# Sums of squares over partitions: two single-pass products of a high and a low part for three of five x parts

**Trace summary.** The page is one execution under the profiler, slowest core; times in us unless marked ns, Lnnn a source line. Parts: engine busy times, 40 slices in busy tenths (PEclk is TensorE's granted clock), DMA queues, the critical chain, the costliest instruction groups (busy, mean ns, idle before and its releaser), DMA issues.

```text
span 346.5 us, 6244 instructions; the slowest of 8 cores (344.7 to 346.5 us)
## 1 busy us (share of the span) xinstructions
PE 337.9 (98%) x2512; PEld 320.1 (92%) x2512; DVE 176.2 (51%) x389; ACT 152.9 (44%) x279; POOL 88.8 (26%) x79
## 2 busy tenths in 40 slices
PE   8989999999999999999999999999999999999993
PEld 7989999999999987888888999999999999999992
DVE  1374889999733423444555441166443444434442
ACT  1163665103224824566655003486545455454524
POOL 3020551404332201200000111164444324443220
PEclk9999999999999999999999999999999999999998
DMA  5999999884443205954401999998999999990001
GB/s 148 322 331 328 317 331 323 235 251 129 123 121 123 61 2 135 311 166 168 133 0 35 255 321 307 342 363 279 291 326 314 303 315 335 309 333 13 1 2 61
DMA packets 20765, 74.16 MB, mean 214 GB/s; under 512 B 2304, under 2 KB 2560, under 8 KB 20352
## 3 DMA queue, kind: packets, MB, share of 16 engines
q1 hardware_dynamic: 20592, 73.50, 67.2%
q10 hardware_dynamic: 144, 0.26, 0.2%
HBM read 73.22 MB, written 0.52 MB: 213 GB/s over the span
## 4 chain that ended last, share of the span: by engine, by line
PE 90%; DMA 4%; SPq 2%; ACT 1%; issue 1%; DVE 0%; ACTq 0%
PE psum L1579 25%; PE psum L1326 14%; PE psum L1294 9%; PE psum L1293 9%; PE psum L1295 9%; DMA early_raw<-weights 4%; PE psum L1541 4%; PE psum L1598 3%; PE psum L1604 3%; PE psum L1600 3%; PE psum L1374 2%; PE psum L1511 2%; PE psum L1468 2%; PE psum L1451 1%; PE psum L1498 1%; SPq L685 1%
## 5 line engine op out<-in xcount | busy, mean ns | idle before, releaser
L1579 PEld LDWEIGHTS psum<-hn_normed,raw 128*128 128x128 f32 x672 | 78.3, 190 | 1.7
L1579 PE MATMUL psum<-hn_normed,raw 128*128 128x130 f32 x672 | 78.4, 274 | 0.0
L642 POOL TENSOR_TENSOR slab_lo<-raw,slab_hi 128x768 fp32r<-128x768 f32 x24 | 43.6, 1818 | 66.3 <-ACT slab_hi L931 66.3
L1326 PE MATMUL psum<-xg,raw 128*128 128x130 f32 (+2 forms) x368 | 47.5, 287 | 0.7 <-DMA raw<-weights 0.7
L1326 PEld LDWEIGHTS psum<-xg,raw 128*128 128x128 f32 x368 | 46.0, 196 | 1.3 <-DMA raw<-weights 1.2
L1255 DVE SCALAR_TENSOR_TENSOR acc<-psum,cols,acc 128x128 f32<-128x128 f32 x48 | 16.8, 351 | 46.9 <-ACT acc L962 46.9
L962 ACT ACTIVATE acc<-psum,cols 128x128 f32<-128x128 f32 x48 | 19.3, 453 | 29.7 <-PE psum L1579 29.5
L1293 PE MATMUL psum<-x_hi,wk_hi 128*128 128x256 f32 (+1 forms) x80 | 25.1, 314 | 0.0
L931 ACT ACTIVATE slab_hi<-raw 128x1024 fp32r<-128x1024 f32 x24 | 24.9, 1042 | 0.0
L1295 PE MATMUL psum<-x_hi,wk_lo 128*128 128x256 f32 (+1 forms) x80 | 24.3, 304 | 0.0
L1294 PE MATMUL psum<-x_lo,wk_hi 128*128 128x256 f32 (+1 forms) x80 | 24.3, 304 | 0.0
(11 more groups left out here) (202 smaller groups left out, 664.4 us busy)
## 6 DMA issues: line engine op xcount, KB each, us to landing
raw<-weights SPq DMA_DIRECT2D x114, 512.0 KB, 7.7
early_raw<-weights SPq DMA_DIRECT2D x13, 512.0 KB, 15.2
x_past<-x_past SPq DMA_DIRECT2D x2, 1024.0 KB, 17.1
raw<-weights SPq DMA_DIRECT2D x6, 256.0 KB, 8.3
x_past<-x_past SPq DMA_DIRECT2D x1, 1088.0 KB, 20.1
final_g<-final_norm SPq DMA_DIRECT2D x1, 512.0 KB, 7.1
x_past<-x_past SPq DMA_DIRECT2D x1, 384.0 KB, 11.4
own_block<-x_own SPq DMA_DIRECT2D x1, 324.0 KB, 3.6
```

Source lines behind the costliest of these rows:

```text
L642: e.tensor_tensor(slab_lo[j % SPLITS][:, part], raw_of(("down", j))[:, :, :].rearrange("p k n -> p (k n)")[:, part], slab_hi[j % SPLITS][: ...
L1326: last = e.matmul(psum[:, unit_bank(u), 0:TC - t0], w[:, k, :], xg[:, k, t0:TC], start=k == 0, stop=k == KC - 1)
L1579: last = e.matmul(psum[:, UP_BANKS[j % 3] + which, 0:T], w[:, k, :], normed[:, k, :], start=k == 0, stop=k == KC - 1)
```

**Starting point.**

| what | before |
|---|---|
| time, median of 3 runs | 347.59 us (347.12 to 348.75) |
| the profiled execution: time | 348.3 us |
| its span, slowest core | 346.5 us (all cores 344.7 to 346.5) |
| PE busy | 337.9 us (98%), 2,512 matmuls |
| DVE busy | 176.2 us (51%); 21.50 of the 23 us from 43 to 66 us, 23.78 of the 24 us from 66 to 90 us |
| ACT busy, POOL busy | 152.9 us (44%), 88.8 us (26%) |
| chain that ended last | PE 90%, DMA 4% |
| PE waits in all | DMA of weights 1.3 and 0.7 us, POOL (ones) 1.1, ACT (prob) 0.2 |
| granted clock, core 0 | 0.996 of full; 1.00 from 20 to 120 us |
| L1302, 256 columns, fp32 | two instructions each, mean 378 ns |
| single-pass products of 256 columns in key units | start 0.12 us apart (57.28, 57.40, 57.52 us) |

**Task.**

```python
def rms_norm(x, g):
    x32 = x.astype(jnp.float32)
    y = x32 * lax.rsqrt(jnp.mean(x32 * x32, axis=-1, keepdims=True) + EPS)
    return y.astype(x.dtype) * g

hn = rms_norm(h, norm1[i])              # h: 16 meta tokens + 1024 tokens, 1024 channels
proj = hn @ w_in[i]                     # conv 2*256 | pool 256 | q 512 | k 512 | v 512 | gates 3*1024
...                                     # conv module, pooling, stick-breaking attention
mixed = g[:, :, 0] * y_a + g[:, :, 1] * y_b + g[:, :, 2] * y_c
h = h + mixed @ w_o[i]
h = h + gated_conv_mlp(rms_norm(h, norm2[i]), w_up[i], ffn_dw_w[i], ffn_dw_b[i], w_down[i])
```

**Patch.** For parts 2, 3 and 4 VectorE copies `sq_sum` into an fp32r tile (the high part), waits for it, and subtracts it from `sq_sum` into a second one (the low part). TensorE then does two single-pass products of ones with the high and with the low part, summed in the same bank, in place of one fp32 product. Both tiles lie in the last third of `gate`, so ScalarE's first write of that third (unit 34) waits for the last statistics product.

```diff
+SPLIT_SUMS_FROM = 2
...
+        LATE_GATE = base[0] - size([P, HEADS, T]) - size([P, 3, KC, T]) + 2 * 4 * KC * T
+        sq_sum_hi = place("sq_sum_hi", [P, 512], LATE_GATE, f32r)
+        sq_sum_lo = place("sq_sum_lo", [P, 512], LATE_GATE + size([P, 512]), f32r)
...
@@ ScalarE, unit_evac
                 e.wait_ge(unit_done, u + 1)
+                if name == ("gate", 2 * KC):
+                    e.wait_ge(stat_mm, PARTS + 1)
...
@@ VectorE, part_sum
                 e.tensor_reduce(sq_sum[:, 0:n], squares[:, :, 0:n].rearrange("p k t -> p t k"), axis=AX.X, op=ALU.add)\
                     .then_inc(sq_sum_done, 1)
+                if p >= SPLIT_SUMS_FROM:
+                    e.wait_ge(sq_sum_done, p + 1)
+                    e.tensor_copy(sq_sum_hi[:, 0:n], sq_sum[:, 0:n]).then_inc(sums_hi_done, 1)
+                    e.wait_ge(sums_hi_done, p - SPLIT_SUMS_FROM + 1)
+                    e.tensor_tensor(sq_sum_lo[:, 0:n], sq_sum[:, 0:n], sq_sum_hi[:, 0:n].bitcast(f32), ALU.subtract)\
+                        .then_inc(sums_lo_done, 1)
...
@@ TensorE, part_stat
                 if p >= 1:
                     e.wait_ge(std_done, p)
+                if p >= SPLIT_SUMS_FROM:
+                    e.wait_ge(sums_hi_done, p - SPLIT_SUMS_FROM + 1)
+                if p >= SPLIT_SUMS_FROM:
+                    one_pass = ones[:, :].bitcast(f32r)
+                    e.matmul(psum[:, STAT_BANK, 0:n], one_pass, sq_sum_hi[:, 0:n], start=True, stop=False)
+                    e.wait_ge(sums_lo_done, p - SPLIT_SUMS_FROM + 1)
+                    e.matmul(psum[:, STAT_BANK, 0:n], one_pass, sq_sum_lo[:, 0:n], start=False, stop=True)\
+                        .then_inc(stat_mm, 1)
+                    return
                 e.matmul(psum[:, STAT_BANK, 0:n], ones[:, :], sq_sum[:, 0:n], start=True, stop=True)\
                     .then_inc(stat_mm, 1)
```

More of the change, by code:

```diff
@@ L343, in build_program @@
         att = take("att", [P, HEADS, T])
+        LATE_GATE = base[0] - size([P, HEADS, T]) - size([P, 3, KC, T]) + 2 * 4 * KC * T
+        sq_sum_hi = place("sq_sum_hi", [P, 512], LATE_GATE, f32r)
+        sq_sum_lo = place("sq_sum_lo", [P, 512], LATE_GATE + size([P, 512]), f32r)
+        assert 2 * size([P, 512]) <= 4 * KC * T
         R_EARLY = base[0]
@@ L500, in build_program @@
         consts_set = sem("consts_set")
+        sums_hi_done, sums_lo_done = sem("sums_hi_done"), sem("sums_lo_done")
         squares_done, sq_sum_done, stat_mm = sem("squares_done"), sem("sq_sum_done"), sem("stat_mm")
```

**Predicted.** TensorE, busy nearly throughout, was taken to bound the kernel; its saved 0.6 us is spent waiting for a late psum bank, and the unit starts 3.0 us late: 347.6 + 3.0 = 350.6 us, range 348.5 to 351.6.

**Effect.** The edit cost 1.4% of the run time.

| what | before | after |
|---|---|---|
| time, median of 6 runs each | 347.52 us | 352.25 us |
| ratio of the times, 95% interval | | 1.0137 (1.0116 to 1.0157) |
| the profiled execution: time | 348.3 us | 351.7 us |
| span, slowest core (all cores) | 346.5 us (344.7 to 346.5) | 349.9 us (347.6 to 349.9) |
| PE busy, matmuls | 337.9 us, 2,512 | 338.6 us, 2,512 |

The change made the kernel slower by 1.37%, which is 4.8 us (4.0 to 5.5).

What follows compares the result with a forecast made beforehand.

Steps and rivals of the forecast that it cites:

- What bounds the stage, and the bank with 1.2 us of slack: TensorE is busy nearly throughout; its gate unit at 65.62 needs the bank VectorE empties by 64.41, leaving 1.2 us slack.
- The saving of 0.6 us from six single-pass products: On TensorE, two single-pass products take 0.24 us instead of 0.46; three such replacements save about 0.6 us.
- The price of a pair, 0.9 us: On VectorE, a copy of 0.25 and a subtraction of 0.41 us, with two waits for its own results, some 0.9 us.
- The collision with GpSimd: VectorE's third pair waits for GpSimd's long subtraction, ending near 65.6; what followed the reduction starts 4.1 us late.
- Unit 25 late by 3.0 us: TensorE's gate unit that started at 65.62 waits for the psum bank, free near 68.6, and starts 3.0 us late.
- the unit starts 3.0 us late: The sum's last step: nothing behind TensorE's delayed gate unit gives time back, so 347.6 + 3.0 = 350.6 us.
- The strongest way to end not slower: Third pair doesn't wait for GpSimd: bank 2.4 us late, unit 1.3 late, 348.9 us; within 0.5% had chance 0.18.
- the rival: The strongest way to end not slower: third pair free of GpSimd, 348.9 us; chance of within 0.5% was 0.18.

Runs made afterwards that it cites:

- the last part alone: The changed kernel with copy, subtraction and single-pass products only for the last part (272 columns), parts 2 and 3 as before the change: 351.32 us, ratio 1.0110 at full clock.
- its repeat: The change as it is, run again on another chip against the kernel before: 352.67 us, ratio 1.0144 (1.0125 to 1.0163).

**Why the direction was right and the size was not.**

The prediction was 350.6 us with a range up to 351.6; measured were 352.25 us, 4.8 us over the kernel before instead of 3.0.

**The main cause.** Of VectorE's three new pairs of a copy and a subtraction, the third, for the sums of the last x part, waits for a GpSimd subtraction of 4.8 us. With it the psum bank of unit 20 is emptied late, TensorE waits 2.6 us before unit 25, and on most cores its clock then drops to the half level for some microseconds. With GpSimd's subtraction held back until the third pair is done, the loss fell from 5.0 to 0.9 us on the same chip. With that last pair as the only one of three it was 3.8 us.

**What bounds the stage, and the bank with 1.2 us of slack: right.** TensorE waited for nothing there before and waits for exactly that bank after, on every core.

**The saving of 0.6 us from six single-pass products: right on the engine, spent in the wait.** Where the sums were ready, a pair of single-pass products saved 0.2 us over the fp32 one: on core 0 the stretch from unit 13's gate products to the end of the first statistics product went from 2.22 to 2.03 us. On the slowest core TensorE came to the low products before the subtractions had ended (the low product of the second pair starts at 55.56, its subtraction ends at 55.51), and the second pair lost about 0.35 us there. Either way the third came ahead of a wait of 2.6 us, so nothing of it reached the end.

**The price of a pair, 0.9 us: near.** The second pair, which met no GpSimd, put what followed its reduction 1.06 us back on core 2 (4.63 us from start to start against 3.57), and the third, once it was out of GpSimd's way, 0.72 us on core 0 (4.64 against 3.92 on core 2 before).

**The collision with GpSimd: right.** Forecast was that the third pair waits for GpSimd's long subtraction and that what follows it comes 4.1 us late. Counted from the gate products ahead of the first statistics product, the reciprocal behind it came 21.05 us in before (39.27 to 60.32 on core 2) and 25.38 after (38.83 to 64.21): 4.3 us late. The forecast rested on a scaling with two inputs that GpSimd had held up before; the traces after show that a copy, with one input, is held up as well. The Trainium skill, "SBUF — State Buffer", section "Who interferes with whom", says that a copy or cast can use a two-port mode in which it and GpSimd exclude each other for a whole instruction, and that a tensor_reduce never contends. The trace agrees: copies of 2.11 and 2.88 us beside GpSimd (the change, and the last part alone) and of 0.29 and 0.30 without it, while the reduction took 3.96 us with GpSimd running beside it and 3.91 without.

**Unit 25 late by 3.0 us: right.** From the gate products ahead of the first statistics product to unit 25 it was 25.32 us before (39.27 to 64.59 on core 2) and 28.48 after (38.83 to 67.31): 3.16 us, which is the 4.3 us of the bank less the slack. Over the eight cores it was 2.2 to 3.2 us; on core 0, from whose rows the forecast was made and where the first two products did not wait, 2.31 us. So 3.0 fits the slowest core and is somewhat high for most.

**The step that failed: "the unit starts 3.0 us late", and nothing added behind it.** The sum ended at the wait, as if the products behind it ran at the pace of before. They did not: the 64 instructions from unit 25 on took 8.90 us on the slowest core, against 7.14 before, so 1.76 us are missing from the sum, and 3.16 + 1.76 = 4.9 us is near what was measured (4.8). That core was 0.44 us ahead at the start of the stretch, so its span grew by 4.5 us (345.4 to 349.9). The experiment that isolates the term filled the wait with 2.4 us of products whose results nobody reads: unit 25 started as late as with the change, the clock stayed full on all cores, the 64 instructions took 7.25 us, and the loss was 2.9 us (1.8 to 4.0; by the medians 2.4), in line with the 3.0 that the prediction had. They took 7.25 us too on the two cores on which the change left the clock full, so 1.65 of the 1.76 us are the clock. That TensorE had stood idle just before its clock fell was to be seen only in the trace after; before, it had no wait of that length once it ran. The Trainium skill, "TensorE: Matmul & The Clock Gate", section "What's actually happening", says that the clock is passed at half or full rate by how busy the engine has lately been, and the runs agree: from 60 to 76 us the clock fell on 14 of 24 cores that waited 2.3 to 2.6 us, and on none of 16 that waited 0.8 to 1.0 us (GpSimd held back), nor on the 8 that were kept busy. The clock of a core as a mean over its span, which every execution has, says the same: in those that count for the ratios it was 0.993 or less on 30 of 40 cores with the change and 14 of 24 in its repeat, 13 of 32 with the last pair alone, none of 32 with the wait filled, 1 of 72 with GpSimd held back and 1 of 136 in the kernel before. So a lower clock is seen without the long wait as well, though seldom; where it came from in those two executions is not shown.

**Why the end sees all of it.** The time is that of the slowest core. After the change the cores without the fall ended at 347.6 us, 2.4 over the 345.2 of before (the median core); the others at 349.2 to 349.9. With six of eight cores hit, the slow ones set the time.

**The strongest way to end not slower** was that the copy does not wait for GpSimd: 348.9 us was given for it. Made to happen, it took 348.35 us against 347.36, so the rival was priced at +1.3 and measured +0.9 us (0.3 to 1.5).

**What to carry to other kernels.**

Before small work is put on an engine without gaps, follow it to the next buffer that another engine waits for, and lay the third engine's timeline beside it: a pair of 0.7 us of work cost 2 us and more because GpSimd was in the middle of one long instruction. If the sum ends in a new wait of TensorE where it never stood still before, price the units behind the wait at the lower clock as well, and for the slowest core, not the mean one. If such a wait can't be removed, products whose results nobody reads can stand in it: here that took back about 2 of 5 us (measured on another chip than the 5), and ordering the two engines took back 4.

**What the runs showed that was not expected.**

- A wait of 2.3 to 2.6 us was followed by the lower clock on some cores and not on others of the same execution: 6 of 8 cores in the change, 5 of 8 in its repeat, 3 of 8 with the last part alone. It cost a core that was hit about 1.7 us. In executions without a trace, six cores with the change had a mean clock of 0.988 and spans of 350.0 to 352.1 us, where the longest traced one has 350.0; what happened there is not shown.
- At a granted clock of 0.88 to 0.91 the last part alone gave a ratio of 0.9997 (0.9970 to 1.0025), where it gave 1.0110 at full clock. TensorE came to unit 25 so late that four cores of eight had no wait for the bank and the others 1.2 to 1.8 us. There the change with the products of ones put into its wait cost 0.39% against the kernel before; the change as it is was not run at that clock, so how much of this the added products cost stays open.
- A one-input copy on VectorE from SBUF to SBUF waited for GpSimd's two-input subtraction: with the last part alone it ended 0.15 us behind it (63.51 against 63.36 us).
